# A hybrid decoder step: the scan's weighted x moves from GpSimd to ScalarE

**Profile.** How to read it: one execution, slowest core, us unless ns; L and a number is a source line. 1 busy time by engine, 2 the same in 40 slices (tenths; PEclk the granted TensorE clock), 3 DMA queues, 4 the chain that set the end, 5 groups by cost and what they waited for, 6 DMA issues and landing times. The chain is left out here.

```text
span 3324.9 us, 52687 instructions
## 1 busy us (share of the span) xinstructions
PE 2990.4 (90%) x19092; PEld 2838.7 (85%) x19092; DVE 1555.6 (47%) x2326; ACT 979.5 (29%) x1956; POOL 409.9 (12%) x548
## 2 busy tenths in 40 slices
PE   3799999999999788888888776999889999997998
PEld 2799999999999776777767635999879999997998
DVE  5355555511111177777777554455453333233443
ACT  2222222221121143444434302333242112122332
POOL 2000000000000032222332232000020000000100
PEclk7899999999999899999999875999999999998999
DMA  2222222222242303432234426564432122215543
GB/s 77 83 90 90 90 90 90 90 103 90 90 137 90 101 14 78 103 70 64 64 75 85 157 89 217 195 207 150 157 108 75 67 73 85 77 58 185 176 140 107
DMA packets 238756, 348.22 MB, mean 105 GB/s; under 512 B 154520, under 2 KB 173288, under 8 KB 238368
## 3 DMA queue, kind: packets, MB, share of 16 engines
q1 hardware_dynamic: 233264, 325.10, 30.8%
q0 software_dynamic: 5360, 21.40, 1.8%
HBM read 253.24 MB, written 93.22 MB: 104 GB/s over the span
## 5 line engine op out<-in xcount | busy, mean ns | idle before, releaser
L534 PE MATMUL pps<-h_hi,pwh 128*128 128x358 f32 (+1 forms) x2112 | 688.1, 326 | 15.9 <-DVE pwl L599 15.9
L534 PE MATMUL pps<-h_lo,pwh 128*128 128x358 f32 (+1 forms) x2112 | 689.6, 327 | 0.0
L534 PE MATMUL pps<-h_hi,pwl 128*128 128x358 f32 (+1 forms) x2112 | 687.1, 325 | 0.0
L534 PEld LDWEIGHTS pps<-h_hi,pwh 128*128 128x128 f32 x2112 | 397.2, 188 | 16.3 <-issue 16.3
L534 PEld LDWEIGHTS pps<-h_hi,pwl 128*128 128x128 f32 x2112 | 398.6, 189 | 0.0
L534 PEld LDWEIGHTS pps<-h_lo,pwh 128*128 128x128 f32 x2112 | 397.4, 188 | 0.0
L2253 PE MATMUL u_ps<-f_hi,up_wh 128*128 128x358 f32 (+1 forms) x1056 | 345.6, 327 | 8.1 <-DVE up_wl L2245 8.1
L599 DVE TENSOR_TENSOR pwl<-pw,pwh 128x1024 fp32r<-128x1024 f32 x88 | 107.8, 1225 | 508.7 <-ACT pwh L547 501.7
L2253 PE MATMUL u_ps<-f_lo,up_wh 128*128 128x358 f32 (+1 forms) x1056 | 345.3, 327 | 0.0
L2253 PE MATMUL u_ps<-f_hi,up_wl 128*128 128x358 f32 (+1 forms) x1056 | 344.5, 326 | 0.0
L2253 PE MATMUL merge_ps<-merge_yh,merge_wh 128*128 128x358 f32 (+1 forms) x576 | 191.5, 333 | 32.0 <-DVE merge_yl L2399 23.7
(11 more groups left out here) (445 smaller groups left out, 5250.6 us busy)
## 6 DMA issues: line engine op xcount, KB each, us to landing
projected<-pO SPq DMA_DIRECT2D x88, 536.0 KB, 2.9
pw<-in_w_in SPq DMA_DIRECT2D x88, 512.0 KB, 3.8
merge_w<-in_w_out SPq DMA_DIRECT2D x72, 512.0 KB, 3.5
down_w<-in_w_down SPq DMA_DIRECT2D x48, 704.0 KB, 4.1
up_w<-in_w_up SPq DMA_DIRECT2D x44, 512.0 KB, 4.5
chunk<-projected SPq DMA_DIRECT2D x5, 3744.0 KB, 16.7
scan_chunk<-projected SPq DMA_DIRECT2D x5, 3744.0 KB, 16.8
wo_w<-in_w_o SPq DMA_DIRECT2D x24, 512.0 KB, 3.5
```

What stands on the lines that cost most here:

```text
L534: ins = pe.matmul(ps[:, 3 * u + n, 0:cn], l[u][:, k, :], r[:, k, c0:c0 + cn], start=(k == 0 and a == 0), stop=(k == KD - 1 and a == 2))
```

**Old kernel.**

| | before |
|---|---|
| time, median of 3 runs | 3324.05 us (3320.22 to 3326.15) |
| profiled execution, its own time | 3326.73 us |
| its span in the trace | 3324.9 us |
| TensorE matmul busy | 2990.4 us, 90% |
| VectorE busy | 1555.6 us, 47% |
| ScalarE busy | 979.5 us, 29% |
| GpSimd busy | 409.9 us, 12% |
| mean granted TensorE clock | 0.944 |

**Computes.**

```python
def step(h, inp):
    xc, Bc, Cc, dtc = inp
    acum = jnp.cumsum(dtc * Ag, axis=1)
    seg = acum[:, :, None] - acum[:, None, :]
    decay = jnp.exp(jnp.where(causal[None, :, :, None, None], seg, -jnp.inf))
    cb = jnp.einsum('bign,bjgn->bijg', Cc, Bc)
    wgt = decay * cb[..., None] * dtc[:, None]
    y = jnp.einsum('bijgh,bjghp->bighp', wgt, xc)
    y = y + jnp.einsum('bign,bghpn->bighp', Cc, h) * jnp.exp(acum)[..., None]
    last = acum[:, -1]
    wj = jnp.exp(last[:, None] - acum) * dtc
    h = h * jnp.exp(last)[..., None, None] + jnp.einsum('bjgh,bjghp,bjgn->bghpn', wj, xc, Bc)
    return h, y
```

**Patch.** The four products on GpSimd, each `wx` = `xdt` times `W` for a group of 8 heads (104 x 512), are gone. In their place ScalarE makes 8 instructions for a group, one for a head (104 x 64), each an `activation` Copy with a scale per partition, which is the head's column of `W`. They stand behind `out_scale` for group 0, behind the copies of X of level `l` (and behind `ssd_decay(l + 2)`, for l < 2) for group `l + 1`. TensorE's wait and VectorE's wait are moved to the new semaphore.

```diff
@@ tensor, ssd_rest(g)
-                    pe.wait_ge(p_wx.sem, p_wx.at(r, g + 1))
+                    pe.wait_ge(a_wx.sem, a_wx.at(r, g + 1))
@@ scalar, body
+                def weights(g):
+                    act.wait_ge(v_xdt.sem, v_xdt.at(r, g + 1))
+                    act.wait_ge(m_h.sem, m_h.ahead(r))
+                    for hd in range(g * HPG, (g + 1) * HPG):
+                        ins = act.activation(wx[0:c, hd, :], xdt[0:c, hd, :], ACT.Copy, scale=tab["W"][0:c, bass.ds(t, 1), hd:hd + 1])
+                    ins.then_inc(a_wx.sem, 1)
...
                 if not first:
                     out_scale(r - 1)
+                weights(0)
                 ssd_decay(1)
                 for l in range(nl):
                     for pair in range(4):
...
                         act.activation(X[0:c, pair, 0:n], ps[0:c, PAIR[pair], 0:n], ACT.Copy).then_inc(a_X.sem, 1)
                     if l < 2:
                         ssd_decay(l + 2)
+                    if l < 3:
+                        weights(l + 1)
@@ vector, body
-                    dve.wait_ge(p_wx.sem, p_wx.ahead(r))
+                    dve.wait_ge(a_wx.sem, a_wx.ahead(r))
@@ gpsimd, body
                 for g in range(G):
-                    pool.wait_ge(v_xdt.sem, v_xdt.at(r, g + 1))
-                    pool.wait_ge(m_h.sem, m_h.ahead(r))
                     hs = slice(g * HPG, (g + 1) * HPG)
-                    pool.tensor_tensor(wx[0:c, hs, :], xdt[0:c, hs, :], bcast(at("W", t)[:, hs], PS), ALU.mult).then_inc(p_wx.sem, 1)
 
                     pool.wait_ge(a_x.sem, a_x.at(r, g + 1))
                     pool.tensor_tensor(y[0:c, hs, :], y[0:c, hs, :], bcast(drow[0:c, hs], PS), ALU.mult).then_inc(p_y0.sem, 1)
```

More of the change, by code:

```diff
@@ L781, in scan_phase @@
         p_y0 = E("p_y0", 4)
-        p_kw, p_mat, p_wx = E("p_kw"), E("p_mat", 2 * levels), E("p_wx", 4)
+        p_kw, p_mat, a_wx = E("p_kw"), E("p_mat", 2 * levels), E("a_wx", 4)
         block = ctx.enter_context(nc.Block())
@@ L1110, in _ @@
         def _(act):
-            prime(act, a_sdec, a_qsq, a_ksq, a_B, a_cb, a_ln, a_rs, a_dec, a_ysq, a_yln, a_yrs, a_x, a_yn, a_osq, a_oln,
+            prime(act, a_wx, a_sdec, a_qsq, a_ksq, a_B, a_cb, a_ln, a_rs, a_dec, a_ysq, a_yln, a_yrs, a_x, a_yn, a_osq, a_oln,
                   a_ors, a_k, a_kT, a_kbT, a_X, a_vn, a_decL, a_id, a_R)
@@ L1481, in _ @@
         def _(pool):
-            prime(pool, p_y0, p_mat, p_wx, p_kw)
+            prime(pool, p_y0, p_mat, p_kw)
             pool.wait_ge(consts_in.sems[0], consts_in.at(0))
```

**After the run.** New time over old: 1.0244, so slower.

The changed kernel takes 3405.64 us (median of 4 runs, 3403.36 to 3408.38) beside 3322.89 us for the kernel before: a ratio of 1.0244, 95% interval 1.0228 to 1.026, so 83 us slower. The forecast was 36 us slower, between 3338 and 3382 us.

A forecast was written before the change was run, and what follows sets the result against it. No engine is full; a chain through TensorE, VectorE and ScalarE bounds each chunk by when weighted x is ready. 4.7 - 1.1 = 3.6 us per chunk, 36 us in ten, gives 3360 us, between 3338 and 3382.

The forecast's parts named there:

- The direction and the place: Scan chunk: weighted x free for groups 0 and 3, on the chain for groups 1 and 2; slower, chance 0.90.
- the copies of X: ScalarE queue, behind the products: the copies come after them and slide along; no size given.
- The size of one wait: Groups 1 and 2: weighted x ready at 1405.94 instead of 1403.59, 2.35 us, twice in a chunk, 4.7 us.
- the estimate of the products: ScalarE's head products: 0.2 us per 64-column product, 1.7 us for eight.
- the sum: Per chunk: 4.7 - 1.1 = 3.6 us slower, 36 us in ten chunks.
- The gain in the opening: Head of the chunk: GpSimd loses 4 of its 8 us, giving back some 1.1 us of a full VectorE stretch.
- The prediction's strongest way to a faster kernel: Head products near 0.1 us each hide in TensorE's slack, VectorE gains 2 us a chunk: 3310 us; chance of faster 0.06.

**Why the prediction was right in its sign and wrong in its size.**

The measured time is 83 us longer, and the forecast was 36 us. The main cause: ScalarE starts the eight products of group 1, and again those of group 2, only behind the decays of the next group, at the moment when TensorE needs them. TensorE waits, and the granted clock of its matmuls falls with these waits. Moving the same products one call forward, ahead of the decays, brought the kernel from 3405.64 us to 3318.86 us, which is the time of before (ratio 0.9988, 95% interval 0.9975 to 1.0002).

Below, the opening of a chunk is the part from `xdt` to the new state of group 0, and a stretch is the part from one group's new state to the next. The scan grew by 86 us. Of these, 56 us are the waits (ten chunks, two of 2.82 us in each). Some 39 us are what else the three stretches of the ten chunks grew by, and they go with the low clock: TensorE is busy 51 us longer in the scan with the same 4740 matmuls, at a mean granted clock of 0.89 for 0.94, and 29 us went away when TensorE was kept at work in the waits. About 1 us a chunk comes back in the opening.

- The direction and the place were right. The prediction said that ScalarE makes the products of groups 0 and 3 in time in which it is idle, and that those of groups 1 and 2 land on the chain that sets the chunk's time. With the products made as a spare copy that nobody waits for, and GpSimd's kept, the kernel took 3328.28 us (1.001, 0.9998 to 1.0022): ScalarE's 2.01 us behind the decays cost nothing in the three stretches (7.46, 7.46 and 7.32 us, as before), only the wait for them does. So the copies of X, which the prediction saw slide along behind the products and gave no price, cost nothing there either.
- The size of one wait was put at 2.35 us and is 2.82 us: a stretch with the wait takes 10.28 us at a granted clock of 1.00 where it took 7.46 us. Of the 0.47 us, 0.31 us is the estimate of the products, 1.7 us for eight where 2.01 us was measured. Its own 0.2 us for one makes 1.6 us for eight, and a straight line through the two durations that it named (0.64 us for 512 columns, 0.29 us for 104) gives 0.26 us for one and 2.05 us for eight. Another 0.05 us pass between the last product and TensorE's start, and L940, the product of `wx` and `btok`, took 1.12 us for 1.02 us behind a wait even at a granted clock of 1.00. One product of 64 columns takes 0.337 us, and each further one (2.01 - 0.337) / 7 = 0.239 us. The Trainium skill ("VectorE: DVE Perf Modes", the section on the TRN2 errata) gives ScalarE 224 + FD/Accel cycles at 1.2 GHz for an instruction from SBUF to SBUF, where FD is its number of columns; with an Accel of 1 that makes an estimate of 240 ns for 64 columns. The step between products here (239 ns) agrees with it, the duration of a single one (337 ns) is above it. A 512-column pass with the same kind of scale takes 2.54 / 4 = 0.64 us, so eight small ones are 3.1 times as dear as one of the same width.
- The step that failed is that the sum (two waits, less the gain in the opening) had no term for TensorE's clock. It took the matmuls behind the wait at their old durations, without giving a reason. In one chunk of the changed kernel L940 takes 1.64 us for 1.02 us after 2.55 us of idleness, and the granted clock of the stretches is 0.94, 0.79 and 0.76 where it was 0.93, 1.00 and 1.00: part of the time at the lower of its two levels, 1.2 for 2.4 GHz. The three stretches grew by 3.27, 5.33 and 1.25 us, 9.85 us in all; two waits of 2.82 us are 5.64 us, and the other 4.2 us are the low clock. Even the stretch up to group 3, rightly called free of a wait, pays 1.25 us of it. The trace of the kernel before had the price already: in the opening TensorE stood idle for 3.25 us, and L940 behind that took 1.91 us where it takes 1.02 us in the next stretch.

```profile
1392.96 1.09 PE L857 MATMUL scan_ps<-c_ident,scan_chunk 128*104 128x128 f32 x4 [3.25 <-DVE scan_tmp L1342]
...
1395.23 1.91 PE L940 MATMUL scan_ps<-scan_wx,scan_btok 104*128 104x512 f32 x2
```

- That the clock costs time of its own was shown by work put into the wait. With two more products on TensorE ahead of each wait, the kernel fell from 3405.64 to 3376.39 us, and where its clock stayed at 1.00 a stretch took 10.28 us for the 10.74 and 12.79 us of the changed kernel. The Trainium skill ("TensorE: Matmul & The Clock Gate", the section on HAM oscillation) describes a kernel whose matmuls start slow again after every wait for data from memory, with waits of some 3 to 5 us. This case's trace agrees in part, for shorter waits and for another engine: L940 took 1.64 us for 1.02 us after 2.55 us of idleness in the chunk above, but only 1.12 or 1.13 us behind the first wait in five of the ten chunks, so not every wait was followed by slow matmuls.
- The gain in the opening was right: 1.1 us said, 1.07 us measured (21.01 us for 22.08). GpSimd's products were its cause, since with them kept the opening is 22.11 us. VectorE's busy time in the opening of one chunk fell from 18.05 to 17.01 us. Two of its instructions shrank: one of 8 columns from 0.97 us beside GpSimd to 0.17 us, and the one that makes `kbn` (1024 columns) from 1.68 to 1.21 us.
- The prediction's strongest way to a faster kernel, 3310 us, was products of 0.1 us each that hide in TensorE's slack and 2 us a chunk gained on VectorE. Neither came: a further product takes 0.239 us and the gain is 1.07 us. Where the products do hide, made ahead of the decays, the kernel gained 4 us, within its uncertainty, since only 0.20 us of the 1.08 us that its opening gained is left in the period of a chunk. The rest is given back in two chunks whose first stretch was at a low clock (9.24 us at a granted clock of 0.73, for 7.46 us) and at the ends of chunks.

The new sum for one chunk is 2 x 2.82 us for the waits, 4.2 us for the clock, -1.07 us in the opening and 0.26 us behind group 3: 9.0 us for the 3.6 us forecast.

**What to carry to other kernels.**

When work moves into another engine's queue, look at what stands ahead of it there: ScalarE had 4.8 us of idle time just before, spent waiting for what the decays need, and two calls in the other order would have used it. Charge a new TensorE wait not only with its length but also with matmuls at the lower clock; here the second was three quarters of the first (4.2 us for 5.64 us in a chunk). Look for that price in the trace of before: the same matmul at both levels, here 1.91 us and 1.02 us. And eight narrow ScalarE instructions in place of one wide one are paid per instruction: 2.01 us for 0.64 us.

**What the runs showed of the hardware that I had not expected.**

With two waits of 2.55 us in a chunk, where there had been none, the granted clock of the second stretch was 0.79 for 1.00, and 0.76 for 1.00 in the next one, which has no such wait. Two dispensable products of 104 x 512 (1.88 us) ahead of each wait kept ten of sixteen stretches at 10.28 to 10.30 us, with a granted clock of 1.00 in the two shown, and made the kernel 29 us faster by work that nobody needs. Why the other six went slower is open.

With ScalarE's same products placed where they hide, two of eight chunks still had a first stretch of 9.24 and 9.36 us for 7.46 us, at granted clocks of 0.73 and 0.72. In the kernel before, no chunk had that. What decides which chunk starts so is open.
